# Gates of the dense tokens in PSUM for the one-hot product, and 80 dots instead of 48 inside the spreading

## The edit

The transposed rows, columns and gates of the dense tokens stood together in SBUF; now the gates stand in PSUM bank 5, behind the 128 place numbers, and are copied there by an instruction of their own. Of the dots, 80 instead of 48 are done between the batches, one or two behind each, 12 instead of 44 behind the last. The gathers of those dots are set at five in three tiles, one tile later than the batch whose dot frees the slot; the rest come one every two tiles.

```diff
-        chosenT = at(18432, 3, TD)
+        chosenT = at(18432, 2, TD)
...
+        gate_row = bank[5][:, P:P + TD]
...
         TOP_DOTS = 36
         BATCHES = TD // HB
         FIRST_SPREAD = 52
+        SPREAD_DOTS = TOP_DOTS + BATCHES * 5 // 3
...
             if n < TOP_DOTS:
                 return 17 + n
-            if n < TOP_DOTS + BATCHES:
-                return FIRST_SPREAD + n - TOP_DOTS
+            if n < SPREAD_DOTS:
+                return FIRST_SPREAD + 1 + (n - TOP_DOTS) * 3 // 5
             if n < PICKS:
-                return FIRST_SPREAD + BATCHES + (n - TOP_DOTS - BATCHES) * 10 // 17
+                return FIRST_SPREAD + BATCHES + (n - SPREAD_DOTS) * 2
...
             for t in range(ND):
                 dve.wait_ge(chosen_turned, t + 1)
+                v.tensor_copy(gate_row[:, t * P:(t + 1) * P], bank[2 + t][:, 2 * P:3 * P]).then_inc(chosen_out, 1)
                 v.tensor_copy(chosenT[:, :, t * P:(t + 1) * P],
-                              bank[2 + t][:, 0:3 * P].rearrange("p (a b) -> p a b", a=3)).then_inc(chosen_out, 1)
-            dve.wait_ge(chosen_out, ND)
+                              bank[2 + t][:, 0:2 * P].rearrange("p (a b) -> p a b", a=2)).then_inc(chosen_out, 1)
+            dve.wait_ge(chosen_out, 2 * ND)
...
-                row, column, gate = (chosenT[:, n, batch * HB:(batch + 1) * HB].unsqueeze(2).to_broadcast(whole_batch)
-                                     for n in range(3))
+                row, column, gate = (x[:, batch * HB:(batch + 1) * HB].unsqueeze(2).to_broadcast(whole_batch)
+                                     for x in (chosenT[:, 0], chosenT[:, 1], gate_row))
...
                 v.tensor_tensor(hot2[:, slot, :], hot2[:, slot, :], gate, ALU.mult).then_inc(hot_ready, 1)
-                dots_to(TOP_DOTS + batch + 1)
+                dots_to(TOP_DOTS + (batch + 1) * 5 // 3)
             dots_to(PICKS)
...
-                    pe.wait_ge(chosen_out, ND)
+                    pe.wait_ge(chosen_out, 2 * ND)
```

## The program it belongs to

```python
def peer_ffn(h, w_pq, sub_keys, u_exp, v_exp):      # called with T = 512 tokens, blocks of 128
    def block(xb):
        q = (xb @ w_pq).reshape(PEER_BLOCK, PEER_HEADS, 2, D_KEY // 2)
        s = jnp.einsum("thpd,hpnd->thpn", q, sub_keys).astype(jnp.float32)
        s_top, i_top = lax.top_k(s, PEER_TOPK)
        cand = (s_top[:, :, 0, :, None] + s_top[:, :, 1, None, :]).reshape(PEER_BLOCK, PEER_HEADS, PEER_TOPK * PEER_TOPK)
        best, ci = lax.top_k(cand, PEER_TOPK)
        i1 = jnp.take_along_axis(i_top[:, :, 0, :], ci // PEER_TOPK, axis=-1)
        i2 = jnp.take_along_axis(i_top[:, :, 1, :], ci % PEER_TOPK, axis=-1)
        e = i1 * N_KEYS + i2
        gate = jax.nn.softmax(best, axis=-1)
        u = u_exp[e]
        v = v_exp[e]
        act = jax.nn.gelu(jnp.einsum("thkd,td->thk", u, xb))
        return jnp.einsum("thk,thkd->td", (gate * act).astype(xb.dtype), v)
```

## Where the time went without the edit

| | before |
|---|---|
| median of three runs | 2540.87 us (2537.48 to 2545.16) |
| profiled execution | 2542.93 us, span 2540.7 us, granted clock 0.995 |
| busy: TensorE, VectorE, ScalarE, GpSimd | 98%, 64%, 38%, 51% |
| 1584 to 1862 us (spreading) | TensorE busy 275.88 of 278, VectorE 266.93, GpSimd 157.78; DMA share 0.90, 293 GB/s |
| 1870 to 1990 us (behind the spreading) | TensorE busy 114.87 of 120, VectorE 52.16, GpSimd 104.13; DMA share 0.99, 375 GB/s |
| one spreading tile on TensorE | 24 products 4.16 us, 16 one-hot pieces 1.78 us |

### Its profile

How to read it: one execution, slowest core, us unless ns; L and a number is a source line. 1 busy time by engine, 2 the same in 40 slices (tenths; PEclk the granted TensorE clock), 3 DMA queues, 4 the chain that set the end, 5 groups by cost and what they waited for, 6 DMA issues and landing times.

```text
span 2540.7 us, 32932 instructions
## 1 busy us (share of the span) xinstructions
PE 2482.4 (98%) x12421; PEld 2088.5 (82%) x12421; DVE 1617.2 (64%) x2551; ACT 969.6 (38%) x1572; POOL 1300.2 (51%) x674
## 2 busy tenths in 40 slices
PE   9999999999999999999999999999999999999998
PEld 6876766878786777788789999999999888888886
DVE  2336243766402624322279896999864699999996
ACT  3256455222223334523333333343433333333333
POOL 3630323444454432044434787555578676676662
PEclk9999999999999999999999999999999999999999
DMA  5320212555433222022223898888999899999992
GB/s 211 116 67 1 68 65 75 199 194 179 151 106 108 83 75 67 26 92 93 98 83 106 276 302 291 287 300 292 299 347 391 323 365 363 361 368 368 363 363 92
DMA packets 212733, 508.92 MB, mean 200 GB/s; under 512 B 18400, under 2 KB 101344, under 8 KB 212192
## 3 DMA queue, kind: packets, MB, share of 16 engines
q1 hardware_dynamic: 123696, 338.22, 38.1%
q0 software_dynamic: 36864, 134.23, 14.8%
q10 hardware_dynamic: 52016, 34.36, 4.3%
HBM read 454.31 MB, written 52.43 MB: 199 GB/s over the span
## 4 chain that ended last, share of the span: by engine, by line
PE 84%; POOL 4%; DVE 3%; ACT 3%; DMA 3%; issue 2%; SPq 0%; ACTq 0%; DVEq 0%
PE bank L2041 69%; PE bank L2523 3%; POOL weight_split L787 3%; PE bank L2140 3%; DMA ring<-weights 2%; PE bank_and L2041 2%; PE bank_and L2011 2%; PE bank L2022 1%; ACT weight_split L928 1%; PE bank L2130 1%; POOL weight_split L803 1%; PE bank_and L2116 1%; PE bank L2116 1%; PE bank_and L2353 0%; POOL arena L814 0%
## 5 line engine op out<-in xcount | busy, mean ns | idle before, releaser
L2041 PE MATMUL bank<-h_split,weight_split 128*128 128x384 f32 (+1 forms) x5640 | 1154.3, 362 | 22.4 <-POOL weight_split L803 8.6
L2041 PEld LDWEIGHTS bank<-h_split,weight_split 128*128 128x128 f32 x5640 | 1007.6, 188 | 143.1 <-issue 20.2
L787 POOL TENSOR_TENSOR weight_split<-ring,weight_split 128x1024 fp32r<-128x1024 f32 x185 | 464.2, 2509 | 779.0 <-ACT weight_split L928 778.9
L2041 PE MATMUL bank<-late_weight_split,weighted_split 128*128 128x512 f32 x2268 | 514.8, 389 | 0.0
L2041 PEld LDWEIGHTS bank<-late_weight_split,weighted_split 128*128 128x128 f32 x2268 | 425.7, 188 | 88.2
L814 POOL DMA_INDIRECT arena<-weights,arena x256 | 315.0, 1231 | 210.6 <-DVE arena L1798 124.3
L803 POOL TENSOR_TENSOR weight_split<-ring,weight_split 128x1024 fp32r<-128x1024 f32 x129 | 310.0, 2404 | 66.0 <-ACT weight_split L1282 63.5
L928 ACT ACTIVATE weight_split<-ring 128x1024 fp32r<-128x1024 f32 x185 | 195.0, 1054 | 295.0 <-PE bank L2041 278.1
L1282 ACT ACTIVATE weight_split<-ring 128x1024 fp32r<-128x1024 f32 x130 | 137.7, 1060 | 397.4 <-PE bank L2041 294.7
L1939 DVE TENSOR_TENSOR arena<-arena 128x384 f32<-128x384 f32 x128 | 228.8, 1788 | 3.8 <-DMA arena<-expert_acts 3.5
L803 POOL TENSOR_TENSOR late_weight_split<-ring,late_weight_split 128x1024 fp32r<-128x1024 f32 x63 | 152.0, 2412 | 103.6 <-ACT late_weight_split L1282 102.8
(11 more groups left out here) (337 smaller groups left out, 2772.7 us busy)
## 6 DMA issues: line engine op xcount, KB each, us to landing
ring<-weights SPq DMA_DIRECT2D x493, 512.0 KB
expert_acts<-arena SPq DMA_DIRECT2D x128, 192.0 KB
gates_spread<-arena ACTq DMA_DIRECT2D x24, 1024.0 KB
arena<-gates_spread SPq DMA_DIRECT2D x96, 256.0 KB
arena<-expert_acts SPq DMA_DIRECT2D x128, 192.0 KB
arena<-weights,arena POOLq DMA_INDIRECT x256
arena<-bias_sel ACTq DMA_DIRECT2D x1, 2048.0 KB, 7.7
arena<-bias_band ACTq DMA_DIRECT2D x1, 2048.0 KB, 8.1
```

Of the source, the lines that this page charges most:

```text
L787: nc.gpsimd.tensor_tensor(w_split[:, (count - 1) % 2, 1, :], ring[:, n % RING, :], w_split[:, (count - 1) % 2, 0, :], ALU.subtract).then_i ...
L2041: ins = mm(*args, start=start, stop=stop)
```

## Forecast, written ahead of the run

TensorE was taken to set the pace, at 5.94 us a tile in the spreading and 4.17 behind it. The terms 2540.9 - 2.1 - 8 + 0.5 + 1.5 gave about 2533; predicted 2532.5 us, range 2525 to 2544.

## Measured

Change in run time: -0.46%.

| | before | after |
|---|---|---|
| median | 2541.43 us (2537.48 to 2545.16, 6 runs) | 2529.18 us (2528.18 to 2531.32, 6 runs) |
| ratio after to before | | 0.9954, 95% interval 0.9944 to 0.9964 |
| profiled execution, its span | 2542.93, 2540.7 us | 2528.8, 2526.6 us |
| granted clock | 0.995 | 0.996 |
| 1584 to 1862 us: VectorE busy | 266.93 us | 255.28 us |

A forecast was written before the change was run, and what follows sets the result against it.

The forecast's parts named there:

- the main term: 28 tiles behind the spreading: 12 dots left instead of 44, about 8 of 8.6 us expected back.
- The small terms: First split 2.1 us saved, copies at the turn 0.5 us lost, late tiles or rows 1.5 us lost.
- 32 dots with their gathers leave the stretch behind the spreading: The 28 tiles there took 125.4 us where 117 would do; about 8 us expected back.
- Why the stretch was too long before: Behind the spreading, 8.6 us were put down to late weight tiles and GpSimd's splits with gathers between them.
- About 2 us at the first split: At the first spreading tile, gathers one tile later let GpSimd's next split go first, saving the 2.1 us wait.
- less 0.5 for more copies: Three further copies at the turn were to cost about 0.5 us.
- 1.5 us given back to the fuller DMA engines: 32 gathers, 17 MB, move into the spreading; 293 GB/s become some 355; 1.5 us allowed for late tiles or rows.
- the way to a slower kernel (2548 us): DMA engines saturate in the spreading, late rows delay dots: 0.35 us a tile, 17 us; slower overall had chance 0.15.
- VectorE fits because the gates are in PSUM: In the spreading, the gate product falls from 2.26 to 1.22 us, so a 5.8 us batch fits under 5.94.
- the sentence that VectorE alone gains nothing: In the spreading TensorE sets the pace, so shorter VectorE work alone gains the run nothing.
- The turn to the down products: After the up products, the turn may start a little sooner, making 2532.5 us likeliest against the sum of about 2533.

## Review

### Why the prediction was right, and which of its steps missed

The prediction was 2532.5 us with a range of 2525 to 2544; the kernel takes 2529.18 us. The range reached above the 2541 us of the kernel before, so that lying in it says little; what was right is the direction and the main term. The small terms and one cause were not, and the change brought more than forecast: 12.25 us between the medians, against 8.4.

**The main cause: 32 dots with their gathers leave the stretch behind the spreading.** Forecast: the last 28 up tiles take 125.4 us where TensorE needs 117, and about 8 of the 8.6 us come back. Measured: 8.7 us between the two profiles; the 672 products of these tiles ran in 116.64 us without a gap. This is shown, not only argued: with the gathers and dots moved and the gates left in SBUF the kernel took 2530.5 us (ratio to before 0.9964, interval 0.9950 to 0.9978), with the gates moved alone 2539.5 us (1.0005, 0.9994 to 1.0016).

**Why the stretch was too long before.** Forecast: late weight tiles and GpSimd's splits with gathers between them. Both are real, and each alone is enough to keep most of it. When the gathers brought only a quarter of each row, the DMA share fell from full to 0.75, and the stretch still took 124.2 us, as GpSimd needs 4.43 us a tile for its split and 1.7 gathers. With plain loads of as many bytes (of other rows than the picked ones) GpSimd was busy 22 us less than that, and the stretch took 129.0 us (1.8 of them by a lower granted clock behind a wait), held by late tiles: ScalarE waited 37.0 us for them. Only taking the gathers out removed both. That is why the whole change brings 12.25 us by the medians (2541.43 to 2529.18), where cutting the bytes brought 3.0 (2539.57 to 2536.54).

**About 2 us at the first split, less 0.5 for more copies.** The forecast saved the wait of 2.1 us for GpSimd's first split of the spreading. The wait did go. But two gathers are now set behind the second spreading tile (tile 53), and the second waits for a dot of the next batch, so the third tile's split comes 0.7 us late. The three copies cost 0.2 us (TensorE stood 1.11 us for them instead of 0.92), not 0.5. So the way to the last one-hot product is 1.2 us shorter, not 1.6. The term missed by the gather that it didn't follow: the rate had gone from one to 5/3 a tile. Nor is it a gain that stays by itself: with only the 48 gathers one tile later, 2.4 us were saved there, but the stretch behind took 129.9 us, and the kernel took 2540.4 us (1.0004, 0.9995 to 1.0014).

The delay has another use, which the prediction didn't see: it is what lets 5/3 dots a tile fit. With the 80 gathers of the changed kernel one tile earlier it took 2580.1 us, 51 more, since GpSimd waits inside one tile of three for a dot of a batch that VectorE may not start yet, with TensorE's next split behind it.

**1.5 us given back to the fuller DMA engines.** Measured: nothing. The spreading moved 355 GB/s, as forecast, and TensorE waited 0.7 us in 278, for the split named above. The allowance, and the way to a slower kernel (2548 us) by rows that come late for their dots, did not come about: VectorE waited for no gather in that stretch.

**VectorE fits because the gates are in PSUM.** The forecast was that the product with the gate falls from 2.26 to 1.22 us, and that the longer batches fit under TensorE's 5.94 us a tile by that. The duration was right (1.21), and so was the sentence that VectorE alone gains nothing. The cause was wrong: the move to PSUM wasn't needed. With the gates left in SBUF and the new schedule the batches fit too (VectorE busy 256.07 of 278 us) and the kernel took 2530.5 us, where 2550 to 2555 had been expected. The 2.26 us came of two things together, two operands in SBUF and the hour: the product met GpSimd's split in all batches but the first, and always ended 1.08 to 1.10 us after it. In the old schedule the gates in PSUM took it down to 1.21 us; with the gates in SBUF the new schedule did, to 1.23 on average, as the product there met at most the last 0.3 us of a split. The Trainium skill, page "SBUF — State Buffer", section "Who interferes with whom", says that a VectorE instruction with two SBUF inputs contends with a GpSimd instruction that reads SBUF, and that the order of issue decides who blocks. The trace agrees: the product that started 0.94 us into a split of 2.40 us took 2.55, and in the kernel with the new schedule and the gates in SBUF the 33 gathers that started within such a product took 1.76 to 1.96 us, the other 47 at most 0.97.

**The turn to the down products.** It was to start a little sooner. The chain of waits shows 6.01 us between the last up product and the first down product before and after, though VectorE idled 47.3 us ahead of its step there instead of 10.1: that chain runs from the last up product over ScalarE's split of a weight tile and VectorE's two steps on the weighted activations, and holds no dot.

**The size.** The two profiles differ by only 9.9 us from the first transposition of the picks on (1.2 up to the last one-hot product, 8.7 behind it). The profiled execution of the kernel before is the best of its kind there. From that transposition to the end of the up products the four profiles of kernels with the full stretch took 415.5 us (before), 418.2 (gates alone in PSUM), 417.4 (48 gathers one tile later) and 418.8 (plain loads), and the two with 12 dots left there 405.6 (changed) and 405.4 (the same with the gates in SBUF). Their means differ by 12.0 us, near the 12.25 of the medians. By these profiles the main term is worth 8.7 to 13 us (125.6 to 129.9 against 116.9), more than the 8 forecast. With one profile for each kernel, that is an estimate.

### What to carry to other kernels

Side work that fills an idle engine in one stage has to be paid in every queue that it passes: count its bytes on the DMA engines and its issues in GpSimd's program apart, per tile of the engine that sets the pace, and move it to the stage in which both still have room. When a program-ordered engine must wait for a slot, put that wait behind the work which the pace-setting engine needs next, and check it again when the rate changes. A duration that is twice that of its neighbours may be a meeting of two engines that repeats; before spending a buffer on it, ask whether the new schedule keeps the meeting: here 2.26 us became 1.23 without the buffer. And compare a stretch in more than one profile before pricing it: the same work took 125.6 us in one kernel here and 128.1 in another.

### What the runs showed of the hardware

- Full DMA engines by the profile (share 1.03 to 1.04, 354 to 360 GB/s in the spreading, with the gates stored in packets of some 512 bytes) cost TensorE nothing there, at 5.94 us a tile; in the kernel with plain loads, at a share of 1.00 and 372 GB/s, 28 tiles of 4.17 us took 129.0 us instead of 116.9, with waits for weight tiles. (1.8 us of that are a granted clock of 0.66 behind one of the waits.)
- GpSimd is held 0.93 to 0.97 us by the issue of a gather of 128 rows (longer where it meets a product as below, and up to 2.49 us in single cases behind the spreading that no run explains). It is the same for pieces of 1 KB and for rows of 4 KB, and 0.55 us for a plain load of 512 KB.
- A VectorE product of two SBUF operands that starts within GpSimd's split ends 1.08 to 1.10 us after the split, in 47 of 47 batches, whether the split still had 1.47 or 0.30 us to run. Alone it takes 1.22 us, and 1.21 with one operand in PSUM, even where it starts within a split (36 of them).
- The other way round, a gather's issue that starts within such a product takes 1.76 to 1.96 us (33 of 80). Where the product has an operand in PSUM, 31 gathers started within it and took 0.95 to 0.96 us.
